# Pooling products of two token groups moved to other steps of the feed-forward, and the pooling's edge table copied to PSUM

**Profiler page.** How to read it: one execution, slowest core, us unless ns; L and a number is a source line. 1 busy time by engine, 2 the same in 40 slices (tenths; PEclk the granted TensorE clock), 3 DMA queues, 4 the chain that set the end, 5 groups by cost and what they waited for, 6 DMA issues and landing times.

```text
span 2198.4 us, 34875 instructions
## 1 busy us (share of the span) xinstructions
PE 2145.4 (98%) x12250; PEld 2084.4 (95%) x12250; DVE 1552.6 (71%) x2708; ACT 1074.2 (49%) x1882; POOL 1079.8 (49%) x818
## 2 busy tenths in 40 slices
PE   8999999999999999999899999989999999999999
PEld 4988889999999999999799999989999999999998
DVE  5679874475569898987965477699887555765546
ACT  4588871444335745333543345656674433333335
POOL 3400012244446566555565664434456566665566
PEclk9999999999999999999999999999999999999999
DMA  9322225336556644442131135534454312222213
GB/s 295 127 95 99 99 89 183 121 91 208 158 163 187 182 146 137 129 147 82 58 106 58 59 106 153 150 119 144 144 181 141 106 58 78 82 83 90 68 58 135
DMA packets 305002, 270.04 MB, mean 123 GB/s; under 512 B 7432, under 2 KB 283456, under 8 KB 304320
## 3 DMA queue, kind: packets, MB, share of 16 engines
q1 hardware_dynamic: 248384, 192.64, 28.9%
q10 hardware_dynamic: 54720, 65.74, 9.1%
q0 software_dynamic: 1728, 9.44, 1.1%
HBM read 239.47 MB, written 28.32 MB: 122 GB/s over the span
## 4 chain that ended last, share of the span: by engine, by line
PE 85%; DVE 8%; issue 3%; DMA 2%; POOL 1%; ACT 1%; SPq 0%; DVEq 0%; ACTq 0%; POOLq 0%
PE bank L1447 80%; PE bank L1480 2%; DVE pool_sum L2942 1%; DMA raw<-in_l_ffn_w_in 1%; PE bank L1507 1%; DVE ring L2731 1%; POOL ring L3169 1%; DMA mod_stage<-in_l_mod_w 0%; PE bank L1531 0%; DVE pool_sum L2955 0%; DVE bank L3039 0%; POOL acc L3087 0%; DVE y_pair L2781 0%; PE bank L1818 0%; DVE lo L2692 0%
## 5 line engine op out<-in xcount | busy, mean ns | idle before, releaser
L1447 PE MATMUL bank<-hi,ring 128*128 128x384 f32 (+1 forms) x2736 | 748.5, 339 | 12.6 <-DVE ring L2731 9.0
L3169 POOL TENSOR_TENSOR ring<-raw,ring 128x512 fp32r<-128x512 f32 x386 | 529.0, 1387 | 378.4 <-ACT ring L2132 377.7
L1447 PE MATMUL bank<-hid_hi,ring 128*128 128x384 f32 (+1 forms) x2112 | 555.4, 339 | 10.6 <-POOL ring L3169 4.0
L1447 PE MATMUL bank<-lo,ring 128*128 128x384 f32 (+1 forms) x1632 | 530.1, 338 | 9.0 <-DVE ring L2731 9.0
L1447 PEld LDWEIGHTS bank<-hi,ring 128*128 128x128 f32 x2736 | 501.9, 188 | 17.3 <-DVE ring L2731 8.5
L2132 ACT ACTIVATE ring<-raw 128x512 fp32r<-128x512 f32 x496 | 296.3, 626 | 448.6 <-PE bank L1447 399.0
L1447 PEld LDWEIGHTS bank<-hid_hi,ring 128*128 128x128 f32 x2112 | 382.9, 188 | 16.5 <-issue 9.9
L1447 PE MATMUL bank<-hid_lo,ring 128*128 128x384 f32 (+1 forms) x1056 | 354.6, 336 | 0.0
L1447 PEld LDWEIGHTS bank<-lo,ring 128*128 128x128 f32 x1632 | 306.1, 189 | 11.0 <-issue 9.7
L1447 PE MATMUL bank<-t_part,ring 128*128 128x384 f32 x1584 | 297.0, 335 | 1.8 <-POOL ring L3169 1.2
L1447 PEld LDWEIGHTS bank<-t_part,ring 128*128 128x128 f32 x1584 | 276.6, 188 | 3.0 <-DVE bank L2746 1.5
(11 more groups left out here) (218 smaller groups left out, 3189.0 us busy)
## 6 DMA issues: line engine op xcount, KB each, us to landing
raw<-in_l_ffn_w_in SPq DMA_DIRECT2D x176, 512.0 KB, 5.3
raw<-in_l_ffn_w_out SPq DMA_DIRECT2D x44, 1024.0 KB, 5.0
mod_quarter<-in_l_mod_w ACTq DMA_DIRECT2D x112, 256.0 KB, 2.9
raw<-in_l_mod_w SPq DMA_DIRECT2D x14, 1024.0 KB, 5.9
raw<-in_l_w_in SPq DMA_DIRECT2D x8, 1024.0 KB, 5.4
mod_stage<-in_l_mod_w SPq DMA_DIRECT2D x6, 1024.0 KB, 12.3
raw<-in_l_w_out SPq DMA_DIRECT2D x6, 1024.0 KB, 6.7
over_hi<-residual ACTq DMA_DIRECT2D x4, 1536.0 KB, 8.6
```

The lines of the kernel that those rows point to most:

```text
L1447: last = pe.matmul(out, w, x, start=start and n == 0, stop=stop and n == len(steps) - 1)
L3169: pool.tensor_tensor(low, src, high, ALU.subtract).then_inc(seg_lo_pool, 1)
```

**Timings so far.**

| what | value |
|---|---|
| median of 3 runs | 2201.36 us (2199.77 to 2203.36) |
| the profiled execution's own time | 2200.56 us |
| its span in the trace | 2198.4 us |
| TensorE (PE) busy | 2145.4 us, 98% |
| VectorE (DVE) busy | 1552.6 us, 71% |
| ScalarE (ACT) busy | 1074.2 us, 49% |
| GpSimd (POOL) busy | 1079.8 us, 49% |
| mean granted TensorE clock | 0.995 |
| PE's share of the chain that ended last | 85% (DVE 8%) |

**Task.**

```python
def centred_window_mean(u32, win):
    t_len = u32.shape[1]
    cs = jnp.pad(jnp.cumsum(u32, axis=1), ((0, 0), (1, 0), (0, 0)))
    t = jnp.arange(t_len)
    lo = jnp.clip(t - win // 2, 0, t_len)
    hi = jnp.clip(t + win // 2, 0, t_len)
    cnt = (hi - lo).astype(jnp.float32)
    return (cs[:, hi] - cs[:, lo]) / cnt[None, :, None]

def pool_mixer(h, pool_w, pool_b, pool_scale):
    bsz, t_len, _ = h.shape
    groups = h.astype(jnp.float32).reshape(bsz, t_len, N_POOL_GROUPS, POOL_GROUP)
    pooled = jnp.stack(
        [centred_window_mean(groups[:, :, gi], win) - groups[:, :, gi]
         for gi, win in enumerate(POOL_WINDOWS)], axis=2)          # windows 2, 4, 8, 16
    y = jnp.einsum('btgc,gcd->btgd', pooled, pool_w.astype(jnp.float32)).reshape(bsz, t_len, D_MODEL)
    y = (y + pool_b.astype(jnp.float32)) * pool_scale.astype(jnp.float32)
    return y.astype(h.dtype)

def swiglu(h, w_in, w_out):
    gate, up = jnp.split(h @ w_in, 2, axis=-1)
    return (jax.nn.silu(gate) * up) @ w_out
```

**Patch.** The products of g0 stand after step 17 and those of g1 after step 25; g2's place is the same. The table of edge factors, which corrects the window means at the ends of the two sequences, was read from `const` in SBUF; now one ScalarE copy puts it into a PSUM bank and VectorE reads it there, in the same instructions. The semaphore of the copy before it counts both copies. Several of the planner's factors and offsets have other values, so that the program order of the engines changes.

```diff
-POOL_AFTER = {NB + 5: 0, 2 * NB + 4: 1, 2 * NB + 6: 2}
+POOL_AFTER = {NB + 6: 0, 2 * NB + 3: 1, 2 * NB + 6: 2}
+EDGES_AT = SPREAD_AT + GU
-STRETCH = {"junction": 2.0, "first": 1.96, "combo": 4.03, "tsum": 1, "mods": 2.5, "last": 1.66, "accs": 1.21,
-           ("last", 0): 4.28, ("turned", 0): 20.16}
-SLACK = {"lo": -0.5, "sum": -2, "add": -0.5, "gsum": -1.5, "mul": -1.0, "silu": -2, "copy": 2.0, "fresh": 1.5,
-         "take": 1.0}
+STRETCH = {"junction": 2.0, "first": 2.35, "combo": 4.03, "tsum": 2.74, "mods": 3.0, "last": 3.96, "accs": 1.21,
+           ("last", 0): 3.71, ("turned", 0): 20.16}
+SLACK = {"lo": -0.5, "hi": -0.5, "sum": -1, "add": -0.5, "gsum": -0.5, "mul": -0.5, "hidlo": 1.0, "copy": 3.0,
+         "fresh": 1.5, "raw": -1.5, "take": 4.5}
+        edges = bank[NORM_BANK][:, EDGES_AT:EDGES_AT + NC - C_EDGE]
-            act.activation(states_t[:, :], bank[NORM_BANK][0:16, 0:P], ACT.Copy).then_inc(states_out, 1)
+            act.activation(states_t[:, :], bank[NORM_BANK][0:16, 0:P], ACT.Copy).then_inc(small_copied, 1)
+            act.activation(edges, const[:, C_EDGE:NC], ACT.Copy).then_inc(small_copied, 1)
-                e0 = C_EDGE + sum(x + z for v, x, z in EDGES if v < w)
+                e0 = sum(x + z for v, x, z in EDGES if v < w)
                     if at_left:
                         ins = dve.tensor_tensor(src[:, first:first + left], src[:, first:first + left],
-                                                const[:, e0:e0 + left], ALU.mult)
+                                                edges[:, e0:e0 + left], ALU.mult)
                     if at_right and right:
                         ins = dve.tensor_tensor(src[:, first + n - right:first + n], src[:, first + n - right:first + n],
-                                                const[:, e0 + left:e0 + left + right], ALU.mult)
+                                                edges[:, e0 + left:e0 + left + right], ALU.mult)
                     if g == 0:
+                        dve.wait_ge(small_copied, 2)
                         for b in range(2):
```

More of the change, by code:

```diff
@@ L1127, in program @@
         y_stored, last_stored = [sem(f"y_stored{i}") for i in range(3)], sem("last_stored")
-        states_ready, states_turned, states_out = sem("states_ready"), sem("states_turned"), sem("states_out")
+        states_ready, states_turned, small_copied = sem("states_ready"), sem("states_turned"), sem("small_copied")
         states_stored = sem("states_stored")
@@ L1410, in _ @@
                 if item == ("w_out", 2):
-                    sp.wait_ge(states_out, 1)
+                    sp.wait_ge(small_copied, 1)
                     sp.dma_start(outs[2].rearrange("b s (k p) -> (b s k) p", p=P), states_t[:, :]
@@ L1517, in norm_sum @@
                 if (g, n) == (0, 1):
-                    pe.wait_ge(states_out, 1)
+                    pe.wait_ge(small_copied, 1)
                 if n == 1:
```

**Outcome.** The edit saved 0.8% of the run time.

The changed kernel took 2184.2 us (median, 2182.17 to 2185.07), the kernel before 2202.36 us beside it: a ratio of 0.992, 95% interval 0.9904 to 0.9936, or some 17.6 us (14 to 21) less.

The account below looks back on a forecast made before the run. TensorE was taken to bound the kernel almost everywhere, so only its stalls could be won: 9 - 4 + 2 = 7 us, 2201.4 - 7 = 2194 us, 8 times in 10 between 2186 and 2204.

Parts of the forecast that it names:

- The new deadlines: The planner's changed factors and offsets: taken as worth nothing either way.
- g0's later place: TensorE's 13.5 us stall ahead of g0's pooling products: about 9 us back, as g0's windows get one pair step more.
- g1's earlier place: g1's windows are due one single step, about 25 us, earlier: its 7.2 us stall may grow by about 4 us.
- g2 was to give 2 us back: g2's pooling has a step more after g1 and may give 2 us back.
- The edge table: Edge products with one operand in PSUM: some 3 us of a full VectorE saved, already within g0's 9 us.
- The copy of the table: The extra ScalarE copy into PSUM: off the path.

**Why the prediction fell short.**

The forecast was 2194 us, 7 less than before: 9 us won at g0's pooling products, 4 lost at g1's, 2 won at g2's, and nothing from the new deadlines or from any other part of the kernel. Measured were 2184.2 us, some 17.6 less. A lead below is the start of a feed-forward step (numbered 0 to 43) in the trace of the kernel before, minus its start in another trace. The changed kernel is 16.1 us ahead at the start of step 34 and stays so. By stretch:

| stretch | forecast, us | changed kernel, us |
|---|---|---|
| up to step 13, ahead of all window sums | 0 | 10.7 |
| step 13 to 18, g0's windows and products | 9 | 3.5 |
| step 18 to 25 | 0 | 0.6 |
| step 25 to 34, g1's and g2's | -4 + 2 | 1.3 (7.5 won up to step 29, 6.2 lost again) |

That the forecast had the right sign is in part luck: two thirds of the gain lie where it had nothing.

The main cause of the outcome: the new deadlines and g0's later place together move VectorE's modulation products to where VectorE has time, long before any window sum runs. At the start of step 13 the new deadlines alone were 0.6 us ahead, the new places alone 0.4 us, both together 9.0 us, the whole change 10.7 us, and the whole change with g0's place put back 1.2 us. The deadline that does most of it is the modulation chain's new factor: both places, the edge table and that factor, with all other deadlines old, had 7.1 of the 10.7 us. The factor makes the chain's products earlier (42 against 14 of one kind from 390 to 500 us; 164, and with the other new deadlines 167, against 197 from 680 to 1000 us, where VectorE was nearly full), and a 3.6 us wait of TensorE at 436 us is gone in all five kernels that have it and in no other. But with g0's old place the factor makes them too early: 56 of them from 390 to 500 us, both in the whole change with g0's place put back and with the new deadlines alone. In both, eight of these products stood between the low parts of g0's input to step 0, TensorE waited 2.2 us for these, and some 5 us of lead were lost in step 0. The later place gives the chain a later due time. The other 3.6 of the 10.7 us come from the other new deadlines, in step 7; what they do there no run isolates.

The steps of the prediction:

- **The new deadlines were taken as worth nothing.** This is the step that failed. Alone they brought 6.0 us (0.9971, 0.9959 to 0.9984). With the places they brought 7.8 us more than the places alone (13.5 against 5.7 us). They set the order of instructions on a VectorE that is 85 to 89% busy from 700 to 1000 us, and that order was not costed at all. With it, everything ahead of the windows was put at nothing, where 10.7 us were won.
- **g0's later place was to give 9 of 13.5 us at its own stall.** Wrong in mechanism. With the new places alone TensorE waited 7.2 us at the same product one step later, as long as before: the planner sets the window sums by their due time, so they moved along with VectorE's order around them, and the later stretch was filled in the same way. The stall shrank to 3.9 to 4.1 us in all four kernels with all of the new deadlines, wherever g0's products stood, and in none of the others. g0's place was worth about 11 us in the whole change (0.997 without it, 0.992 with it), but at the start of the feed-forward: 9.0 us of lead are missing without it at the start of step 2.
- **g1's earlier place was to cost 4 us.** No cost was found, and with the old deadlines a gain. With the places alone the step from 2.2 us behind (start of step 25) to 6.9 ahead (start of step 29) is a gain of 9.1 us, of which 3.6 were lost again by step 30. VectorE was full for one stretch of 20 us (19.3 of 20 from 1440 to 1460 us) where it had been for two (19.4 and 19.5), and a 5.6 us wait for a weight split in step 26 is gone. That g1 and g2 no longer crowd each other is argued from these stretches; moving g1 alone with the old deadlines was not tried. With the new deadlines and g0's old place, g1's new place and the edge table together made no difference that the times can tell (0.997 with both, 0.9971 without).
- **g2 was to give 2 us back.** Near by its wait: 2.3 us in step 28 fell to 0.8 with the places alone. But this gain is among those lost again in step 29.
- **The edge table was to save some 3 us, within the 9.** Near in the time, 2.5 us alone (0.9986, 0.9977 to 0.9995), but partly by luck: the sum counted 16 products and there are 28. With the table in PSUM alone they took 9.2 us less of VectorE's time, and the operations right behind them 4.8 us more.
- **The copy of the table is off the path.** Not contradicted: at step 0 the kernel with the edge table alone was 0.6 us behind, within the 2 us by which the traces differ before that.

Two things stay open. The 7 us between the kernel with only the modulation factor new and the whole change (0.9952 and 0.992) belong to the other deadlines taken together; which of them was not tried. And every kernel with a lead at step 29, the one with the edge table alone excepted, loses 3 to 7 us of it by step 34, the changed kernel 6.2 us: TensorE waits 2.8 us in step 29, where VectorE is full again (19.75 of 20 us from 1540 to 1560 us), and 2.5 us in step 31. No run isolates that.

By their times the parts look additive: places, deadlines and edge table alone make 0.30% + 0.29% + 0.14% = 0.73%, against 0.8% together. By where the time comes from they are not: the early 10.7 us need two of them at once, and the 5.5 us that the places alone won from step 25 to 34 are 1.3 in the whole change.

**What to carry to other kernels.**

When the instruction order of a full engine is derived from deadlines, moving a consumer moves its producers along: here a stall at the consumer kept its length (7.2 us), and what changed was every chain whose deadline counts back through it. Cost a change of deadlines by asking which chain of small, movable work leaves the full stretch and what it meets where it arrives. Test such parts singly and in pairs, and compare the start of the same step in both traces: the end time alone hides a gain and a loss at different places.

**What the runs showed of the hardware.**

A VectorE product over 2 columns took 1.26 us with both inputs in SBUF, and 0.15 us with one input in PSUM. The long ones end with an instruction of GpSimd that reads SBUF, within 0.03 us in all ten that took over 0.25 us; from the timeline of the kernel before, the longest of g0's 16 and what GpSimd did:

```profile
1072.88 1.30 POOL L3157 TENSOR_TENSOR ring_sum<-raw 128x512 f32<-128x512 f32 x1
1072.94 1.26 DVE L2955 TENSOR_TENSOR pool_sum<-pool_sum,const 128x2 f32<-128x2 f32 x1
```

The Trainium skill, "SBUF — State Buffer", section "Who interferes with whom", says that an instruction of VectorE with two inputs in SBUF contends with GpSimd instructions that read SBUF, and one with at most one such input does not, outside VectorE's modes that use two ports. The edge products agree, with 0.158 us as the longest of the 16 in PSUM against 1.262. Not expected was how little of it is kept: taking a tiny operation out passed part of the wait on to the next operation with two inputs in SBUF, whose median rose from 0.416 to 0.974 us, and the kernel gained 2.5 us.
